# Attention with a two-part exponential, a ring of four turned banks and normalization on GpSimd

## The edit

The exponential is issued in two parts, banks 0 and 1 and then bank 2, each with its own sum; VectorE adds the sums before the reciprocal. The scores of the next step wait for the first part, their third bank for the second. The normalization goes from one ScalarE operation to three thirds on GpSimd, and so does the low half of the queries (`q_low`, once in three steps) from VectorE. The transposes of a third wait for that third alone. The turned tiles go round four banks (3 to 6), and all V products use bank 7. VectorE takes its maxima and the two bias operations ahead of all three low halves, where the first low half stood before them. The loops take two blocks of six steps in one turn. The core of the diff:

```diff
-        def turned(r):
-            return ps[0:TT, 3 + r, 0:3 * TT].rearrange("p (a b) -> p a b", b=TT)
+        def turn_bank(odd, s, r):
+            return 3 + (2 * odd + 3 * s + r + 1) % 4
+        def turned(odd, s, r):
+            return ps[0:TT, turn_bank(odd, s, r), 0:3 * TT].rearrange("p (a b) -> p a b", b=TT)
...
+            def q_low(b, gg):
+                pool.wait_ge(a_qh, b * 2 + (gg + 1))
+                nc.gpsimd.sem_inc(c_pool, 1)
+                nc.gpsimd.tensor_tensor(ql[:, gg, :], yf[:, bass.ds(group_col(b, gg), CB)], qh[:, gg, :], ALU.subtract).then_inc(a_ql, 1)
+            def normalize(b, s):
+                pool.wait_ge(a_rc, b * 6 + (s + 1))
+                for c in range(3):
+                    part = prob[s % 2][0:TT, c * CB:(c + 1) * CB]
+                    nc.gpsimd.tensor_tensor(part, part, amax[0:TT, 6 + s % 2:7 + s % 2].to_broadcast([TT, CB]), ALU.mult).then_inc(a_p, 1)
+                if s in (1, 4):
+                    q_low(b + s // 4, 1 - s // 4)
+            q_low(0, 0)
+            for s in range(6):
+                normalize(0, s)
+            with pool.Fori(1, 9) as b:
+                for s in range(6):
+                    normalize(b, s)
...
-            def attend(b, s):
-                g = b * 6 + s
+            def attend(b, s, odd):
                 if not drained(b, s, 0):
-                    act.wait_ge(a_nb, g + 1)
+                    act.wait_ge(a_nb, b * 6 + (s + 1))
                     if begun(b, s, 2):
                         act.wait_ge(a_t, b * 18 + (3 * s - 3))
-                    A(prob[s % 2][0:TT, :].rearrange("p (a b) -> p a b", b=CB), ps[0:TT, 0:3, 0:CB], ACT.Exp, bias=amax[0:TT, 4:5],
+                    A(prob[s % 2][0:TT, 0:2 * CB].rearrange("p (a b) -> p a b", b=CB), ps[0:TT, 0:2, 0:CB], ACT.Exp, bias=amax[0:TT, 4:5],
                       scale=scale_of(qsc, b, s), accum_out=amax[0:TT, 5:6]).then_inc(a_exp, 1)
-                def high(r):
+                    A(prob[s % 2][0:TT, 2 * CB:T], ps[0:TT, 2, 0:CB], ACT.Exp, bias=amax[0:TT, 4:5],
+                      scale=scale_of(qsc, b, s), accum_out=amax[0:TT, 0:1]).then_inc(a_exp, 1)
+                if s in (1, 4) and begun(b, s, 7):
+                    act.wait_ge(a_pv, b * 2 + (s // 3 - 1))
+                    nc.scalar.sem_inc(c_act, 1)
+                    A(yf[:, bass.ds(group_col(b - 1, s // 3), CB)], ps[:, 7, 0:CB], ACT.Copy).then_inc(a_ev, 1)
+                for r in range(3):
                     if begun(b, s, 1) and not drained(b, s, 1):
                         act.wait_ge(a_t, b * 18 + (3 * s - 2 + r))
-                        A(tile_cols(pth, s - 1)[:, 3 * r:3 * r + 3, :], turned(r), ACT.Copy).then_inc(a_ph, 1)
-                high(0)
-                if not drained(b, s, 0):
-                    act.wait_ge(a_rc, g + 1)
-                    A(prob[s % 2][0:TT, :], prob[s % 2][0:TT, :], ACT.Copy, scale=amax[0:TT, 6:7]).then_inc(a_p, 1)
-                high(1)
-                high(2)
-                if s in (2, 5) and begun(b, s, 8):
-                    act.wait_ge(a_pv, b * 2 + (s // 3 - 1))
-                    A(yf[:, bass.ds(group_col(b - 1, s // 3), CB)], ps[:, 6 + s // 3, 0:CB], ACT.Copy).then_inc(a_ev, 1)
+                        A(tile_cols(pth, s - 1)[:, 3 * r:3 * r + 3, :], turned(odd, s, r), ACT.Copy).then_inc(a_ph, 1)
...
-            def q_low(b, gg):
-                dve.wait_ge(a_qh, b * 2 + (gg + 1))
-                nc.vector.sem_inc(c_dve, 1)
-                V.tensor_tensor(ql[:, gg, :], yf[:, bass.ds(group_col(b, gg), CB)], qh[:, gg, :], ALU.subtract).then_inc(a_ql, 1)
-            def attend(b, s):
-                def low(r):
-                    if begun(b, s, 2) and not drained(b, s, 2):
-                        hi, lo = tile_cols(pth, s - 2), tile_cols(ptl, s - 2)
-                        dve.wait_ge(a_ph, b * 18 + (3 * s - 5 + r))
-                        V.tensor_tensor(lo[:, 3 * r:3 * r + 3, :], turned(r), hi[:, 3 * r:3 * r + 3, :], ALU.subtract).then_inc(a_pl, 1)
-                low(0)
+            def attend(b, s, odd):
                 if not drained(b, s, 0):
                     dve.wait_ge(a_mx, b * 18 + (3 * s + 3))
                     dve.wait_ge(a_mn, b * 6 + (s + 1))
                     V.scalar_tensor_tensor(col[4], col[2], scale_of(nqsc, b, s), col[3], ALU.mult, ALU.min).then_inc(a_nb, 1)
-                low(1)
-                low(2)
-                if s in (1, 4) and not drained(b, s, 0):
-                    q_low(b + s // 4, 1 - s // 4)
+                if begun(b, s, 2) and not drained(b, s, 2):
+                    hi, lo = tile_cols(pth, s - 2), tile_cols(ptl, s - 2)
+                    for r in range(3):
+                        dve.wait_ge(a_ph, b * 18 + (3 * s - 5 + r))
+                        V.tensor_tensor(lo[:, 3 * r:3 * r + 3, :], turned(odd, s - 1, r), hi[:, 3 * r:3 * r + 3, :], ALU.subtract).then_inc(a_pl, 1)
                 if not drained(b, s, 0):
-                    dve.wait_ge(a_exp, b * 6 + (s + 1))
-                    V.reciprocal(col[6], col[5]).then_inc(a_rc, 1)
+                    dve.wait_ge(a_exp, b * 12 + (2 * s + 2))
+                    V.tensor_tensor(col[5], col[5], col[0], ALU.add).then_inc(a_sm, 1)
+                    dve.wait_ge(a_sm, b * 6 + (s + 1))
+                    if begun(b, s, 2):
+                        dve.wait_ge(a_p, b * 18 + (3 * s - 3))
+                    V.reciprocal(col[6 + s % 2], col[5]).then_inc(a_rc, 1)
...
-            def attend(b, s):
+            def attend(b, s, odd):
                 gg, i = s // 3, s % 3
                 if not drained(b, s, 0):
                     if i == 0:
                         pe.wait_ge(a_ql, b * 2 + (gg + 1))
-                    if begun(b, s, 1):
-                        pe.wait_ge(a_exp, b * 6 + s)
                     for c in range(3):
+                        if c != 1 and begun(b, s, 1):
+                            pe.wait_ge(a_exp, b * 12 + (2 * s - (1 if c == 0 else 0)))
                         n = CB if c < 2 else CB - (T - TOK)
                         for q, k in ((qh, kh), (qh, kl), (ql, kh)):
                             ins = M(ps[0:TT, c, 0:n], q[:, gg, i * TT:(i + 1) * TT], k[:, gg, c * CB:c * CB + n],
                     jg, jb = ((s - 5 - p) // 3) % 2, (s - 5 - p) // 6
                     if p == 0:
                         pe.wait_ge(a_pl, b * 18 + 3 * (s - 2))
-                        if begun(b, s, 5 + 6):
-                            pe.wait_ge(a_ev, (b + jb) * 2 + (jg - 1))
+                        if begun(b, s, 5 + 3):
+                            pe.wait_ge(a_ev, (b + jb) * 2 + jg)
                     for c in range(3 * p, 3 * p + 3):
                         for v, w in ((vth, pth), (vth, ptl), (vtl, pth)):
-                            ins = M(ps[:, 6 + jg, 0:CB], v[0:TT, jg * 9 + c, :], w[0:TT, jg, c, :], start=(c == 0 and v is vth and w is pth),
+                            ins = M(ps[:, 7, 0:CB], v[0:TT, jg * 9 + c, :], w[0:TT, jg, c, :], start=(c == 0 and v is vth and w is pth),
                                     stop=(c == 8 and v is vtl))
                     if p == 2:
                         ins.then_inc(a_pv, 1)
                 if begun(b, s, 1) and not drained(b, s, 1):
-                    pe.wait_ge(a_p, b * 6 + s)
                     for r in range(3):
-                        if begun(b, s, 2):
-                            pe.wait_ge(a_pl, b * 18 + (3 * s - 5 + r))
+                        pe.wait_ge(a_p, b * 18 + (3 * s - 2 + r))
+                        if begun(b, s, 3) or (s == 2 and r):
+                            pe.wait_ge(a_pl, b * 18 + (3 * s - 6 + r))
                         for j in range(3 * r, 3 * r + 3):
-                            ins = nc.tensor.transpose(ps[0:TT, 3 + r, (j % 3) * TT:(j % 3 + 1) * TT], prob[(s - 1) % 2][0:TT, j * TT:(j + 1) * TT], ident[0:TT, 0:TT])
+                            ins = nc.tensor.transpose(ps[0:TT, turn_bank(odd, s, r), (j % 3) * TT:(j % 3 + 1) * TT], prob[(s - 1) % 2][0:TT, j * TT:(j + 1) * TT], ident[0:TT, 0:TT])
                         ins.then_inc(a_t, 1)
...
```

More of the change, by code:

```diff
@@ L215, in encoder @@
         h_mk = sem("masks_converted")
-        c_sp, c_dve = sem("carrier_sp"), sem("carrier_dve")
+        c_sp, c_act, c_pool = sem("carrier_sp"), sem("carrier_act"), sem("carrier_pool")
         w_land = [sem("unit_landed0"), sem("unit_landed1")]
@@ L270, in encoder @@
         a_nb = sem("exp_bias_ready")
-        a_exp = sem("exp_done")
+        a_exp = sem("exp_part_done")
+        a_sm = sem("exp_sum_ready")
+        a_pad = sem("score_pads_masked")
         a_rc = sem("sum_inverse_ready")
@@ L600, in _ @@
                 split(u, u % 2, 16, first=True)
-            with pool.Fori(1, U_DN[0] // 2) as i:
+            with pool.Fori(1, U_OUT0 // 2) as i:
+                for slot in range(2):
+                    split(i * 2 + slot, slot, i * 16 + 16)
+            split(U_OUT0, 0, 8 * U_OUT0 + 16)
+            def q_low(b, gg):
```

(57 more changed lines are left out.)

## What the kernel has to compute

```python
def attend(qb):                       # G = 3 query heads for each key head
    qb = qb.reshape(B, tq, N_KV_HEADS, G, HEAD_DIM)
    s = jnp.einsum('bqhgd,bkhd->bhgqk', qb, k).astype(jnp.float32) * scale
    p = jax.nn.softmax(s, axis=-1).astype(v.dtype)
    o = jnp.einsum('bhgqk,bkhd->bqhgd', p, v)
    return o.reshape(B, tq, D_ATTN)
```

## Where the time went without the edit

| | |
|---|---|
| median of 3 runs | 2695.66 us (2695.3 to 2695.94) |
| profiled execution | 2697.76 us, its span 2696.0 us |
| TensorE busy over the span | 97% |
| TensorE busy, 260 to 440 us | 175.88 of 180 us |
| VectorE busy, 260 to 440 us | 148.17 of 180 us |
| ScalarE busy, 260 to 440 us | 159.35 of 180 us |
| GpSimd busy, 260 to 440 us | 0.00 of 180 us |
| granted TensorE clock, 230 to 260 us and 260 to 440 us | 0.83 and 1.00 |

### One profiled run, no edit

How to read it: one execution, slowest core, us unless ns; L and a number is a source line. 1 busy time by engine, 2 the same in 40 slices (tenths; PEclk the granted TensorE clock), 3 DMA queues, 4 the chain that set the end, 5 groups by cost and what they waited for, 6 DMA issues and landing times.

```text
span 2696.0 us, 44722 instructions
## 1 busy us (share of the span) xinstructions
PE 2617.3 (97%) x18627; PEld 2355.3 (87%) x18627; DVE 1551.0 (58%) x1844; ACT 913.7 (34%) x1496; POOL 1124.3 (42%) x599
## 2 busy tenths in 40 slices
PE   7988999999999999999999999999999999999998
PEld 7887998999999999999788888888877888788886
DVE  5287887574545433335667777778475444444444
ACT  3115888133333210002343444344234333210003
POOL 3230000347777444444322322324446887444441
PEclk9998999999999999999999999999999999999999
DMA  4010000112333322222111111112113233322221
GB/s 162 24 40 9 0 0 0 47 56 100 107 111 108 142 99 95 95 87 104 40 40 33 34 39 33 41 33 87 40 47 110 98 118 109 139 97 96 94 87 71
DMA packets 175991, 193.43 MB, mean 72 GB/s; under 512 B 7762, under 2 KB 145316, under 8 KB 175814
## 3 DMA queue, kind: packets, MB, share of 16 engines
q1 hardware_dynamic: 157238, 152.29, 17.2%
q10 hardware_dynamic: 18576, 38.55, 3.7%
HBM read 148.61 MB, written 42.21 MB: 71 GB/s over the span
## 4 chain that ended last, share of the span: by engine, by line
PE 82%; DVE 9%; issue 4%; ACT 3%; DMA 1%; POOL 1%; SPq 0%; ACTq 0%; DVEq 0%; POOLq 0%
PE ps L1712 52%; PE ps L1957 9%; PE ps L1954 5%; PE ps L1955 5%; PE ps L1846 3%; PE ps L2055 2%; PE ps L2023 1%; PE ps L1993 1%; DVE kk L1551 1%; DMA tmp<-hidden 1%; ACT prob L782 1%; PE ps L1796 1%; PE ps L2093 1%; ACT kk L995 1%; DVE kk L1548 1%
## 5 line engine op out<-in xcount | busy, mean ns | idle before, releaser
L594 POOL TENSOR_TENSOR wsp<-raw,ones 128x1024 fp32r<-128x1024 f32 x140 | 274.2, 1958 | 1363.4 <-PE ps L1712 1325.8
L1712 PE MATMUL ps<-xh,wsp 128*128 128x348 f32 (+2 forms) x2624 | 625.2, 359 | 11.4 <-DVE xl L1147 7.3
L1712 PE MATMUL ps<-hh,wsp 128*128 128x348 f32 (+1 forms) x2480 | 546.2, 350 | 0.0
L1712 PEld LDWEIGHTS ps<-xh,wsp 128*128 128x128 f32 x2624 | 451.8, 190 | 57.6 <-issue 11.5
L1712 PEld LDWEIGHTS ps<-hh,wsp 128*128 128x128 f32 x2480 | 428.8, 188 | 44.1
L596 POOL TENSOR_TENSOR wsp<-raw,wsp 128x1024 fp32r<-128x1024 f32 x140 | 397.9, 2842 | 11.0
L1712 PE MATMUL ps<-xl,wsp 128*128 128x348 f32 (+2 forms) x1312 | 335.4, 353 | 0.0
L1712 PE MATMUL ps<-hl,wsp 128*128 128x348 f32 (+2 forms) x1240 | 313.9, 350 | 0.0
L1712 PEld LDWEIGHTS ps<-xl,wsp 128*128 128x128 f32 x1312 | 233.8, 190 | 24.3
L1712 PEld LDWEIGHTS ps<-hl,wsp 128*128 128x128 f32 x1240 | 218.1, 188 | 22.3
L887 ACT ACTIVATE hh<-tmp 128x1040 fp32r<-128x1040 f32 (+1 forms) x64 | 68.3, 1067 | 492.2 <-DMA tmp<-hidden 380.2
(11 more groups left out here) (310 smaller groups left out, 4978.9 us busy)
## 6 DMA issues: line engine op xcount, KB each, us to landing
raw<-in_w SPq DMA_DIRECT2D x128, 512.0 KB, 3.9
raw<-in_c_w_in SPq DMA_DIRECT2D x40, 512.0 KB, 3.8
tmp<-hidden SPq DMA_DIRECT2D x32, 520.0 KB, 4.2
tmp<-hidden SPq DMA_DIRECT2D x32, 512.0 KB, 4.2
hidden<-hid ACTq DMA_DIRECT2D x56, 260.0 KB, 2.1
hidden<-hid ACTq DMA_DIRECT2D x56, 256.0 KB, 2.0
raw<-in_ab_w_in SPq DMA_DIRECT2D x12, 512.0 KB, 3.8
xst<-in_x SPq DMA_DIRECT2D x8, 512.0 KB, 6.5
```

The costliest lines, as they stand in the source:

```text
L594: nc.gpsimd.tensor_tensor(wsp[:, slot, 0, :], raw[:, slot, :], one, ALU.mult).then_inc(w_high, 1)
L1712: ins = M(ps[:, 3 * s + c, 0:n], w(a, k), b(k)[:, c0:c0 + n], start=(k == first and a == 0 and b is xa), stop=(k == last and a == 1))
```

## Forecast, written ahead of the run

A ring of engines was taken to pace the 54 attention steps; a step falls from 4.13 to 3.9 us, gaining near 11.5 us in all, less 1 or 2 us in the drain: 2686 us, range 2679 to 2693 us.

## Measured

The kernel now needs 0.82% more time.

| | before | after |
|---|---|---|
| median | 2695.8 us (2695.3 to 2697.0, 4 runs) | 2719.55 us (2710.84 to 2722.47, 4 runs) |
| ratio to before, 95% interval | | 1.0082 [1.0059, 1.0105] |
| profiled execution, its span | 2697.76, 2696.0 us | 2710.84, 2709.0 us |
| first exponential of the attention to its last | 220.55 us | 239.94 us |
| median step, exponential to exponential | 4.12 us | 4.48 us |

The kernel became slower. The attention takes 20.7 us longer in the profile (253.3 - 232.6), and that is most of the 23.8 us between the medians. The profiled execution is the fastest of the four, and it reached its first exponential 7 us earlier than the profile of before (227.14 against 234.27 us), before the pipeline of steps begins, so its span understates the loss.

What follows compares the result with a forecast made beforehand.

Steps and rivals of the forecast that it cites:

- The pace is set by a ring: 54 attention steps before the change: 1.36 us to next scores, 0.78 us to maxima, 1.99 us to next exponential; 4.13 us.
- the ring through VectorE: Attention step after the change: maxima to exponential 1.99 us, both parts about 1.45, sum and reciprocal about 0.4; 3.85 to 3.95 us.
- off the path: GpSimd's normalization in an attention step: about 0.65 us a third, some 2.1 us a step with gaps, not setting the pace.
- The strongest way to the other side: GpSimd thirds cost 1.12 us beside busy VectorE, transposes wait, two steps 8.6 us, about 2705 us; slower by over 0.2%: 0.08.
- A gain near 11.5 us, less 1 or 2 us in the drain: All attention steps: 0.22 us gained a step; normalization through GpSimd lengthens the drain, taking back 1 or 2 us.

## Review

### Why the prediction was wrong

The forecast was 2686 us, faster; measured were 2719.55 us against 2695.8 us. The main cause: while GpSimd normalizes, the two short VectorE operations that turn the maxima into the bias of the exponential wait for the GpSimd operation that is running. They take 0.38 and 0.66 us in place of 0.21 and 0.22 us, and they lie on the ring that sets the pace of the 54 steps. With the maxima moved to PSUM and nothing else altered they took 0.21 and 0.22 us, a step 3.87 us instead of 4.48 us, and the kernel 2690.87 us. The other way round, with four multiplications a step added on GpSimd to the kernel before, for which nothing in the attention waits, they took 0.40 and 0.69 us and the kernel 2729.14 us against 2695.61 us.

- *The pace is set by a ring, not by one engine, and a step takes 4.13 us.* Right for the kernel before. After the change the ring through VectorE sets it, as said: maxima to exponential, both parts of the exponential, added sum and reciprocal, next maxima.
- *That ring takes 3.85 to 3.95 us.* This is the step that failed, in one term: "from the maxima's start 1.99 us to the exponential" was carried over from a trace in which GpSimd did nothing. With GpSimd running it took 2.52 us, and so the ring 4.48 us; with the maxima in PSUM, beside the same GpSimd work, it took 1.90 us. The other terms were near: 1.67 us for both parts where about 1.45 us were said, 0.29 us for sum and reciprocal where 0.4 us were said. With the maxima in PSUM the ring came to 3.87 us.
- *GpSimd takes about 0.65 us for a third and 2.1 us for a step, off the path.* The size was near (0.77 us and 2.22 us). "Off the path" was the second half of the same error: no engine waits long for the result in an ordinary step, but a VectorE operation waits for the engine. The forecast looked for contention in GpSimd's duration alone.
- *The strongest way to the other side was that thirds of 1.12 us make the transposes wait, 2705 us.* The side came true and the mechanism did not. The thirds took 0.77 us, and with the same thirds the step ran at 3.87 us once the bias operations no longer met GpSimd. And the slowest split of 3.30 us, from which the 1.12 us was scaled, had not run at a slower rate: it had waited for VectorE, as the rows below show for one like it.
- *A gain near 11.5 us, less 1 or 2 us in the drain.* Without the bias operations' waits the kernel gains 4.7 us (2690.87 against 2695.61 us). Most of the rest goes to a term that was left out: the low half of the queries stands behind the thirds on GpSimd. With the maxima in PSUM, TensorE idled 0.35 us for it in a step that opens a query block, and the 16 such steps took 4.29 us on average beside 3.87 us for the others. With GpSimd's thirds cut to one column, which takes away both the bias operations' waits and most of this one, the kernel took 2687.79 us. The first steps ran at different clocks in these profiles (granted from 230 to 260 us: 0.83 before, 0.91 with the change), so the 48 steps from the sixth exponential to the last, with a granted clock of 1.00 in each profile, are the ones to compare: 198.6 us before, 216.7 us with the change, 192.6 us with the maxima in PSUM and 188.4 us with the thirds cut to one column. The last is 0.21 us a step below the kernel before, where 0.22 us were forecast. The drain, from the last exponential to the first low half of the next stage, grew from 12.0 to 13.4 us.

The wait stands in the trace of before too, in the stage behind the attention, where VectorE subtracts two tensors of SBUF while GpSimd splits weights (start us, us):

```profile
468.77 2.21 POOL L594 TENSOR_TENSOR wsp<-raw,ones 128x1024 fp32r<-128x1024 f32 x1 [256.60 <-PE ps L1712]
...
469.15 2.93 DVE L1318 TENSOR_TENSOR ml<-y,mh 128x1044 fp32r<-128x1044 f32 x1
...
471.06 3.29 POOL L596 TENSOR_TENSOR wsp<-raw,wsp 128x1024 fp32r<-128x1024 f32 x1
...
472.01 3.44 DVE L1318 TENSOR_TENSOR ml<-y,mh 128x1044 fp32r<-128x1044 f32 x1
...
475.38 1.23 DVE L1318 TENSOR_TENSOR ml<-y,mh 128x1044 fp32r<-128x1044 f32 x1
```

With GpSimd at rest a subtraction took 1.23 us. The one that began at 469.15 us ended 1.10 us after the split that was running (472.08 against 470.98 us), and so did the one that began at 472.01 us (475.45 against 474.35 us). GpSimd waits as well: the split that began at 471.06 us, one of the slow ones, ended 2.27 us after the subtraction in front of it (474.35 against 472.08 us), and the shortest of these splits took 2.35 us in all. The slowest, 3.30 us from 1989.65 us on, ended 2.28 us after the VectorE operation that was running when it began.

The Trainium skill, SBUF — State Buffer, section "Who interferes with whom", says that a VectorE instruction with two SBUF inputs contends with a GpSimd instruction that reads SBUF; the same page of the Trainium skill, section "Summary: rules for kernel authors", adds that the second one to issue is blocked until the first is over. This case's trace agrees: a bias operation that began at 254.07 us just behind the start of a third ended at 254.71 us, with that third (254.69 us), and where GpSimd had stopped it took 0.22 us. The Trainium skill's section "Who interferes with whom" also says that a VectorE instruction with at most one SBUF input, outside the two-port modes, does not contend; the trace agrees here too, with the maxima of a score bank at 0.51 us and the low halves of turned probabilities at 0.51 us beside a busy GpSimd, against 0.52 us each without it.

What stays open: the medians differ by 23.8 us and the attention of the two profiles by 20.7 us, and no run was made to place the other 3 us; the four executions after spread over 11.6 us. Putting the queries' low half ahead of the thirds on GpSimd was not tried.

### What to carry to other kernels

Before work goes to an idle GpSimd, list the VectorE operations that will run beside it and read two operands from SBUF, tiny ones included: each can wait until the GpSimd operation that is running ends, here up to 0.47 us on an operation of 0.22 us, and on a ring this is paid in every step. If all but one of these operands can be placed in PSUM, the wait goes and the move of work can pay: here 2690.87 us, against 2719.55 us with the wait and 2695.61 us before the change. A duration read where the other engine was idle is not the duration beside it: 0.22 us became 0.66 us here. And a wait grows with the other engine's operation, not with one's own, so it is not to be scaled by columns like a rate.

### What the runs showed of the hardware

- A VectorE operation that reads one column for each of two operands waits for GpSimd as a long one does: the bias operations waited up to 0.47 us, and a subtraction of 1044 columns took 2.93 and 3.44 us beside GpSimd's weight splits in place of 1.23 us. The length of GpSimd's operation counts: with each third cut into four pieces of 0.33 us (one execution, 2724.79 us) the bias operations' waits shrank to 0.10 and 0.02 us on average, with thirds of 0.77 us they were 0.17 and 0.44 us.
- Splitting GpSimd's operations is dear: 348 columns took 0.74 us from start to start (2.22 us for three), 87 columns 0.29 us (3.51 us for twelve), so four pieces cost 1.17 us where one cost 0.74 us.
- The exponential of 1044 columns in one took 1.22 us; its parts of 696 and 348 columns, each with a sum, took 0.93 and 0.63 us.
